# The down map of a squared-ReLU MLP as seven half-token products per chunk, and constant products ahead of two early waits

## The edit

The first 14 of the 16 down chunks are computed by a scheme of Strassen's kind. The block of two by two is: tokens in two halves of 64, hidden units in two blocks of 128, outputs in two halves of 512. Seven products of 64 stationary columns with 512 moving columns stand for the eight that such a block takes. Their left sides are sums of hidden blocks (`hidden_forms`, made on VectorE after each hidden group), their right sides sums of weight halves (`weight_forms`, three operations on VectorE for each chunk, up to three chunks ahead). Four banks collect the products, those for the lower and the upper 64 partitions in turn. After the 14th chunk, `swap_halves` on ScalarE and `join_forms` on VectorE put them together and add them to x. The last two chunks are computed as before, in other banks. The norm's factor now goes onto the hidden units, so it is spread over the partitions by a diagonal matrix and one product after the second up chunk. In the opening, five products with constants are issued ahead of the wait for the second early transfer, and five more ahead of the wait for chunk 0.

```diff
-OUT_BANKS = (6, 7, 5)
+OUT_BANKS = (0, 1, 2)
+FAST = FC // 2 - 2
+T_DEPTH = 3
...
+        forms = [sb(f"forms{i}", kb, [P, PAIRS * 2, 4, HD]) for i, kb in enumerate((128, 116))]
+        t_buf = [sb(f"t_buf{i}", 176 + 6 * i, [P, 3 * HN]) for i in range(T_DEPTH)]
...
-            for _ in range(WARM_UP):
-                pe.matmul(ps[:, 7, 0:P], mean_w[:, :], mean_w[:, :], start=True, stop=True)
+            def constant_products(count):
+                for _ in range(count):
+                    pe.matmul(ps[:, 7, 0:P], mean_w[:, :], mean_w[:, :], start=True, stop=True)
+            constant_products(WARM_UP)
...
                 for k in range(KC):
                     if k == KC // 2:
+                        constant_products(FILL)
                         pe.wait_ge(s_second, 16)
                     pe.wait_ge(s_raw, k + 1)
                     mm = pe.matmul(ps[:, 4, 0:CONV_IN], first_gate[k // 4][:, k % 4, :], h_raw[:, k, :], start=k == 0, stop=k == KC - 1)
                 mm.then_inc(s_gt0, 1)
+                constant_products(FILL)
                 pe.wait_ge(*landed(0))
...
                 pe.wait_ge(s_a, d // 2 + 1)
                 pe.wait_ge(*landed(i))
-                w = w_raw[i % SLOTS][:, :].rearrange("p (k n) -> p k n", k=2)
+                w = w_raw[i % SLOTS]
                 last = d == FC // 2 - 1
                 for cols, bank in zip(OUT_PIECES, OUT_BANKS):
                     for e in range(2):
-                        mm = pe.matmul(ps[:, bank, 0:cols.stop - cols.start], a_tr[:, 2 * d + e, :], w[:, e, cols],
-                                       start=d == 0 and e == 0, stop=last and e == 1)
+                        c0 = cols.start if e == 0 else D + (cols.start + HN) % D
+                        n = cols.stop - cols.start
+                        mm = pe.matmul(ps[:, bank, 0:n], a_tr[:, 2 * d + e, :], w[:, c0:c0 + n],
+                                       start=d == FAST and e == 0, stop=last and e == 1)
                     if last:
                         mm.then_inc(s_used, 1)
                 if not last:
                     mm.then_inc(s_used, 1)
+            def down_fast(i, d):
+                w, t = w_raw[i % SLOTS], t_buf[d % T_DEPTH]
+                f = forms[d // KC][:, d % KC, :, :]
+                a11, a12, a22 = a_tr[:, 2 * d, LO], a_tr[:, 2 * d + 1, LO], a_tr[:, 2 * d + 1, HI]
+                if d == 0:
+                    pe.wait_ge(s_rsb, 1)
+                pe.wait_ge(s_forms, d // 2 + 1)
+                pe.wait_ge(*landed(i))
+                pe.wait_ge(s_t, d + 1)
+                def product(bank, rows, lhs, rhs, first, last):
+                    return pe.matmul(ps[rows, bank, :], lhs, rhs, start=first, stop=last)
+                first, last = d == 0, d == FAST - 1
+                b11, t2, b22, b21 = (w[:, c0:c0 + HN] for c0 in range(0, CHUNK, HN))
+                t1, t3, t4 = (t[:, c0:c0 + HN] for c0 in range(0, 3 * HN, HN))
+                if d % 2:
+                    p6 = product(5, HI, f[:, 1, :], t2, d == 1, last)
+                    if last:
+                        p6.then_inc(s_bank, 1)
+                product(4, LO, a11, b11, first, last)
+                p7 = product(4, HI, f[:, 2, :], t3, first, last)
+                product(6, LO, f[:, 3, :], b22, first, last)
+                p5 = product(6, HI, f[:, 0, :], t1, first, last)
+                product(7, LO, a12, b21, first, last)
+                mm = product(7, HI, a22, t4, first, last)
+                if last:
+                    p7.then_inc(s_bank, 1)
+                    p5.then_inc(s_bank, 1)
+                if d % 2 == 0:
+                    mm = product(5, LO, f[:, 1, :], t2, d == 0, d == FAST - 2)
+                mm.then_inc(s_used, 1)
...
+                    if n == 1:
+                        pe.wait_ge(s_diag, 1)
+                        pe.matmul(ps[:, 4, 0:P], mean_w[:, :], rs_diag[:, :], start=True, stop=True).then_inc(s_rsT, 1)
                 if kind == "down":
-                    down(i, n)
+                    if n < FAST:
+                        down_fast(i, n)
+                    else:
+                        down(i, n)
...
+            def swap_halves():
+                act.wait_ge(s_bank, 1)
+                act.activation(b5_copy[:, :], ps[:, 5, :], ACT.Copy).then_inc(s_b5, 1)
+                act.wait_ge(s_r1, 1)
+                act.activation(y_base[LO, :], ps[LO, 4, :], ACT.Copy).then_inc(s_yb, 1)
+                act.activation(y_base[HI, :], r1[HI, :], ACT.Copy).then_inc(s_yb, 1)
+                act.activation(swapped[HI, :], r1[LO, :], ACT.Copy).then_inc(s_swap, 1)
+                act.wait_ge(s_ws, 1)
+                act.activation(swapped[LO, :], w_sum[HI, :], ACT.Copy).then_inc(s_swap, 1)
...
+                        act.wait_ge(s_rsq, 1)
+                        act.activation(rs_diag[:, :], ident[:, :], ACT.Copy, scale=stat[:, 7:8]).then_inc(s_diag, 1)
+                    if n == 1:
+                        act.wait_ge(s_rsT, 1)
+                        act.activation(rs_b[:, :], ps[:, 4, 0:P], ACT.Copy).then_inc(s_rsb, 1)
                     if n >= FG:
                         relu(n - FG)
+                if (kind, n) == ("down", FAST - 1):
+                    swap_halves()
...
+                step(dve.tensor_scalar(stat[:, 6:7], stat[:, 6:7], 1.0 / (D * D), EPS / D, ALU.mult, ALU.add))
+                dve.reciprocal(stat[:, 7:8], stat[:, 6:7]).then_inc(s_rsq, 1)
 
             def hidden(g):
 
                 dve.wait_ge(s_relu, g + 1)
+                if g == 0:
+                    dve.wait_ge(s_rsb, 1)
+                step(dve.tensor_tensor(a_pos[g % 2][:, :, :], a_pos[g % 2][:, :, :],
+                                       rs_b[:, :].unsqueeze(1).broadcast_to([P, 4, P]), ALU.mult))
                 dve.tensor_tensor(a_tr[:, 4 * g:4 * g + 4, :], ps[:, g % 4, :].rearrange("p (b t) -> p b t", b=4),
                                   a_pos[g % 2][:, :, :], ALU.mult).then_inc(s_a, 1)
+            def hidden_forms(g):
+                dve.wait_ge(s_a, g + 1)
+                a = a_tr[:, 4 * g:4 * g + 4, :].rearrange("p (d e) t -> p d e t", e=2)
+                f = forms[g // 4][:, 2 * (g % 4):2 * (g % 4) + 2, :, :]
+                s1, s2, s3, s4 = (f[:, :, j, :] for j in range(4))
+                a11, a12, a21, a22 = a[:, :, 0, LO], a[:, :, 1, LO], a[:, :, 0, HI], a[:, :, 1, HI]
+                step(dve.tensor_tensor(s1, a21, a22, ALU.add))
+                dve.tensor_tensor(s3, a11, a21, ALU.subtract)
+                step(dve.tensor_tensor(s2, s1, a11, ALU.subtract))
+                dve.tensor_tensor(s4, a12, s2, ALU.subtract).then_inc(s_forms, 1)
+            def weight_forms(d):
+                i = AT["down", d]
+                dve.wait_ge(*landed(i))
+                if d >= T_DEPTH:
+                    dve.wait_ge(*used("down", d - T_DEPTH))
+                w, t = w_raw[i % SLOTS], t_buf[d % T_DEPTH]
+                step(dve.tensor_tensor(t[:, 0:D], w[:, HN:HN + D], w[:, 0:D], ALU.subtract))
+                step(dve.tensor_tensor(w[:, HN:D], t[:, HN:D], w[:, 0:HN], ALU.add))
+                dve.tensor_tensor(t[:, D:D + HN], w[:, D + HN:CHUNK], w[:, HN:D], ALU.subtract).then_inc(s_t, 1)
+            def join_forms():
+                dve.wait_ge(s_b5, 1)
+                dve.wait_ge(s_bank, 2)
+                dve.tensor_tensor(r1[:, :], ps[:, 4, :], b5_copy[:, :], ALU.add).then_inc(s_r1, 1)
+                dve.wait_ge(s_bank, 3)
+                dve.tensor_tensor(w_sum[HI, :], ps[HI, 6, :], b5_copy[HI, :], ALU.add).then_inc(s_ws, 1)
+                dve.wait_ge(s_r1, 1)
+                step(dve.tensor_tensor(both[:, :], ps[:, 6, :], r1[:, :], ALU.add))
+                step(dve.tensor_tensor(x2[:, HN:], x2[:, HN:], both[:, :], ALU.add))
+                dve.wait_ge(*used("down", FAST - 1))
+                dve.wait_ge(s_yb, 2)
+                step(dve.tensor_tensor(y_base[:, :], ps[:, 7, :], y_base[:, :], ALU.add))
+                step(dve.tensor_tensor(x2[:, :HN], x2[:, :HN], y_base[:, :], ALU.add))
+                dve.wait_ge(s_swap, 2)
+                dve.tensor_tensor(x2[HI, :HN], x2[HI, :HN], swapped[HI, :], ALU.add)
+                step(dve.tensor_tensor(x2[:, HN:], x2[:, HN:], swapped[:, :], ALU.add))
...
-                        hidden(n - FG)
+                        g = n - FG
+                        hidden(g)
+                        if 2 * g < FAST:
+                            hidden_forms(g)
+                        if g == 5:
+                            weight_forms(0)
+                            weight_forms(1)
+                        if g == 6:
+                            weight_forms(2)
+                if kind == "down":
+                    if n + T_DEPTH < FAST:
+                        weight_forms(n + T_DEPTH)
+                    if n == FAST - 1:
+                        join_forms()
...
```

(41 more changed lines are left out.)

## The computation

```python
def reference(x, ...):
    h = _rmsnorm(x, norm1_g)
    q, k, v, conv_in, gate_logits = jnp.split(h @ w_in, splits, axis=-1)
    y_attn = _sliding_window_sink_attention(rope(norm(q)), rope(norm(k)), v, sinks) @ w_attn_out
    y_conv = _conformer_conv(conv_in, conv_w, conv_b, conv_norm_g, conv_norm_b, w_conv_out)
    merged = gates[:, :, 0] * y_attn + gates[:, :, 1] * y_conv
    x = x + merged @ w_out                                   # 1024 x 1024
    hn = _rmsnorm(x, norm2_g)
    x = x + jnp.square(jax.nn.relu(hn @ w_up)) @ w_down      # 1024 -> 4096 -> 1024
    return x
```

## Baseline

| what | value |
|---|---|
| median of 3 runs | 276.5 us (275.92 to 277.42) |
| the profiled execution: time, span of its slowest core | 277.72 us, 276.1 us |
| TensorE matmul busy | 266.8 us (97%) |
| VectorE busy | 111.2 us (40%) |
| ScalarE busy | 84.3 us (31%) |
| chain that ended last | PE 93%, DMA 4%, POOL 1% |

### One profiled run, no edit

The page is one execution under the profiler, slowest core; times in us unless marked ns, Lnnn a source line. Parts: engine busy times, 40 slices in busy tenths (PEclk is TensorE's granted clock), DMA queues, the critical chain, the costliest instruction groups (busy, mean ns, idle before and its releaser), DMA issues.

```text
span 276.1 us, 4481 instructions; the slowest of 8 cores (272.5 to 276.1 us)
## 1 busy us (share of the span) xinstructions
PE 266.8 (97%) x1848; PEld 187.4 (68%) x1848; DVE 111.2 (40%) x341; ACT 84.3 (31%) x205; POOL 7.5 (3%) x22
## 2 busy tenths in 40 slices
PE   7399999999999999999999999999999999999995
PEld 6399984445965544444444479999999866666663
DVE  1366878879999997556012110202020200000002
ACT  3136776943578792444000031101010100000000
POOL 2003022000000000000000000000000000000000
PEclk9869999999999999999999999999999999999999
DMA  7999999937999999999999999999999993000002
GB/s 173 237 324 342 342 308 310 300 136 228 297 342 322 337 337 336 345 342 326 351 330 345 329 350 325 318 338 333 333 339 336 319 304 141 2 0 0 0 0 76
DMA packets 10675, 72.87 MB, mean 264 GB/s; under 512 B 1184, under 2 KB 1440, under 8 KB 2208
## 3 DMA queue, kind: packets, MB, share of 16 engines
q1 hardware_dynamic: 10368, 71.35, 79.0%
q10 hardware_dynamic: 288, 1.25, 1.3%
HBM read 72.07 MB, written 0.52 MB: 263 GB/s over the span
## 4 chain that ended last, share of the span: by engine, by line
PE 93%; DMA 4%; POOL 1%; ACT 0%; DVE 0%; SPq 0%; issue 0%; DVEq 0%; ACTq 0%
PE ps L358 35%; PE ps L505 20%; PE ps L518 20%; PE ps L403 9%; DMA w_raw<-wts 4%; PE ps L387 2%; PE ps L440 2%; PE ps L469 1%; PE ps L454 1%; POOL x_sq_far L332 1%; PE ps L489 0%; PE ps L482 0%; PE ps L424 0%; ACT x_sq_far L632 0%; PE ps L385 0%
## 5 line engine op out<-in xcount | busy, mean ns | idle before, releaser
L358 PE MATMUL ps<-w_raw,h_t 128*128 128x512 f32 x128 | 57.1, 598 | 0.0
L505 PEld LDWEIGHTS ps<-hn_tr,w_raw 128*64 128x64 f32 x1024 | 55.9, 137 | 0.9 <-issue 0.9
L505 PE MATMUL ps<-hn_tr,w_raw 128*64 128x128 f32 x1024 | 56.3, 273 | 0.0
L518 PE MATMUL ps<-w_raw,a_tr 128*128 128x256 f32 (+1 forms) x192 | 55.4, 451 | 0.0
L949 DVE SCALAR_TENSOR_TENSOR y<-glu,early,y 128x128 f32<-128x128 f32 x180 | 51.3, 360 | 0.4 <-ACT y L659 0.4
L518 PEld LDWEIGHTS ps<-w_raw,a_tr 128*128 128x128 f32 x192 | 36.4, 190 | 18.7 <-issue 15.5
L358 PEld LDWEIGHTS ps<-w_raw,h_t 128*128 128x128 f32 x128 | 23.6, 190 | 28.8 <-issue 28.5
L403 PE MATMUL ps<-h_t,w_raw 128*128 128x158 f32 x192 | 26.4, 298 | 0.0
L403 PEld LDWEIGHTS ps<-h_t,w_raw 128*128 128x128 f32 x192 | 26.0, 190 | 0.5 <-issue 0.5
L1097 DVE TENSOR_TENSOR a_tr<-ps,a_pos 128x512 f32<-128x512 f32 x8 | 5.5, 692 | 46.2 <-ACT a_pos L790 46.2
L1170 DVE SCALAR_TENSOR_TENSOR x<-ps,stat,x 128x256 f32<-128x256 f32 (+1 forms) x3 | 1.7, 573 | 52.7 <-PE ps L518 52.6
(11 more groups left out here) (135 smaller groups left out, 175.1 us busy)
## 6 DMA issues: line engine op xcount, KB each, us to landing
w_raw<-wts SPq DMA_DIRECT2D x65, 1024.0 KB, 17.9
row<-rows ACTq DMA_DIRECT2D x1, 1096.0 KB, 13.3
early<-x_early SPq DMA_DIRECT2D x1, 733.5 KB, 8.1
early<-x_early SPq DMA_DIRECT2D x1, 576.0 KB, 4.3
w_raw<-wts SPq DMA_DIRECT2D x1, 512.0 KB, 11.0
x_own<-x SPq DMA_DIRECT2D x1, 512.0 KB, 4.7
x_far<-x_rest SPq DMA_DIRECT2D x1, 392.0 KB, 14.6
out<-x SPq DMA_DIRECT2D x1, 256.0 KB, 2.3
```

Of the source, the lines that this page charges most:

```text
L358: mm = pe.matmul(ps[:, b, :], lhs[:, k, t], w[:, k4, :], start=k == 0, stop=k == KC - 1)
L505: mm = pe.matmul(ps[e * HD:(e + 1) * HD, g % 4, b * P:(b + 1) * P], w[:, k4, c0:c0 + HD], hn_tr[:, k, :], start=k == 0 and b == 0, stop=k ...
L518: mm = pe.matmul(ps[:, bank, 0:cols.stop - cols.start], a_tr[:, 2 * d + e, :], w[:, e, cols], start=d == 0 and e == 0, stop=last and e == 1)
```

## Expected

The prediction took TensorE to bound the kernel throughout. From 276.5 us, less 5.8 (down map) and 2.0 (opening), plus 0.2 (norm's factor), it reached 268.9 in the likeliest case, 270.4 in the mean; it forecast 269.2 us, range 267.6 to 272.2.

## On the chip

The kernel now needs 2.5% less time.

The changed kernel takes 0.9746 of the time of the kernel before, with a 95% interval of 0.9694 to 0.9799: about 269.5 us for 276.5. The ratio rests on three executions of 269.4 to 270.2 us; in two more, of 288.2 us, a pair of cores ran at a mean clock of 0.93, and these are left out.

What follows compares the result with a forecast made beforehand.

Steps and rivals of the forecast that it cites:

- The down map: Down map: seven products for eight take a fast chunk from 3.46 to 3.03 us; 14 give 6.1 us, booked as 5.8.
- spreading the norm's factor over the partitions: After the second up chunk: the spread adds two short records, 0.2 us at most.
- The step that could have turned it round: Down map: if halves reading different streams don't overlap, a fast chunk costs 6.1 us, the kernel ends near 313 us; slower 0.05.
- VectorE's share: Down map: forming 2048 columns of weights per chunk takes at most 2.6 us plus some 0.1 us of waits, under 3.03.
- The last addition that puts the products together: End of the down map: the join fits under the last two chunks, 6.9 us.
- The term that was off: Opening: with constants in the early waits, 16 records take 2.4 instead of 4.8 us, a gain of 2.0 us.
- its likeliest case: Whole kernel with the opening's clock kept, 7 in 10: 276.5 - 5.8 - 2.0 + 0.2 = 268.9 us.
- Its weighted sum: Whole kernel, mean over clock kept or fallen: 276.5 - 5.8 - 0.7 x 2.0 + 0.3 x 0.5 + 0.2, stated as 270.4 us.

## Review

### Why the prediction was right, and where a term was off

The main cause of the gain is the eighth product that each of 14 down chunks no longer has, on a TensorE that never waits there. The down map shrank from 54.9 to 49.0 us, 5.9 us; the prediction booked 5.8. With the down map changed alone the kernel took 0.9804 of the time before (0.9774 to 0.9835), 5.4 us. The other half microsecond went where the prediction had booked 0.2 us at most, into spreading the norm's factor over the partitions: from the first product of the up map to the first of the down map the slowest core took 57.25 us for 56.78, and the others the same within 0.1 us. With an eighth product put back and every other part of the scheme kept, a chunk took 3.43 us at full clock, for 3.005 with seven and 3.46 before: 14 x 0.43 us is the gain.

The step that could have turned it round was the assumption that two products of 64 columns overlap even when they read different streams; the trace before had shown it only for a shared one, with 128 columns. It held. Two records start within 0.01 us of each other, and when all products were sent to one half of the array, the 14 chunks took 84.5 us for 42.2 at the same clock. Without the overlap the seven products would so have cost 42 us more than with it, and 36 us more than the eight whole ones of the kernel before (14 x 3.46 us).

VectorE's share was priced from one addition of 632 columns at no more than 2.6 us per chunk and 0.1 us of waits, under TensorE's 3.03. It measured 1.22 + 0.69 + 0.69 = 2.60 us, chunks following every 2.60 us where nothing held them, and TensorE never waited for it. VectorE: DVE Perf Modes in the Trainium skill (section The TRN2 errata) states a float32 addition as (N + 151) / 0.96 ns and gives 691 ns for 512 columns; the trace shows 691 to 694. Worked out by it, 1024 columns take 1224 ns, an estimate; the trace shows 1221. That VectorE was a real limit and not a formality was shown by doing the first of the three operations on each chunk's weights twice: a chunk then took VectorE's 3.85 us and the kernel 279.3 us, slower than before the change. The last addition that puts the products together ended at 262.98 us and VectorE then waited 1.25 us for TensorE, so that work lay under the last two chunks as said.

The term that was off is the opening. The prediction booked 2.0 us for the constants in its likeliest case, from the one core it looked at, whose 16 records with chunk 0 took 4.8 us where the full clock takes 2.5. The mean clock stayed up as forecast: of 96 core spans with the constants 5 had a lowered clock, of 136 without them 66. But the constants alone gave 1.0 us (ratio 0.9965, 0.9945 to 0.9984). On top of the changed down map they gave 1.6 us by the difference of the two ratios, 0.58%; the intervals of these ratios overlap, and the mean span of the slowest core went from 270.5 us (six executions) to 268.4 us (three), 2.1 us, so that there 2.0 us is not ruled out. What the prediction left out is what the constants cost where they fill no wait, 1.1 us for each of the two sets. With the constants alone the fastest core of an execution lost 1.2 us (271.2 to 272.4 us in the mean), the mean over the cores did not move (273.7 us both times), and only the slowest core was drawn in, from 275.8 to 274.8 us. The prediction had also not asked what holds the cores once the clock is cured. On the slowest core of the changed kernel it is a first group of eight records at half pace, 2.45 us, ahead of any added constant, and then the constants themselves: the second transfer's conversion began at 9.61 us and the products with it at 11.23 us, right behind the constants.

So the forecast of 269.2 us met the measured 269.5 us partly because small errors cancelled: 276.5 - 5.9 + 0.5 - 1.6 = 269.5, where its likeliest case had 276.5 - 5.8 + 0.2 - 2.0 = 268.9. Its weighted sum was also added up wrong: the terms give 276.5 - 5.8 - 1.4 + 0.15 + 0.2 = 269.65 us, not 270.4.

One belief that came only with the experiments was wrong: that the products must alternate between the halves. Issued one half after the other they took 44.6 us for 42.2, not the 73 to 84 that were expected.

### What to carry to other kernels

Where TensorE is the only limit of a stage and another engine idles beside it, a seven-product scheme in halves of the stationary side is worth an eighth of the products, provided both halves of the array have work and the sums on the other engine stay under the shortened time per chunk; price them before the change, since here 2.60 us of 3.01 were already taken. A wait between two chunks costs more than its own length there: when VectorE set the pace, the half that had three products instead of four stood idle until the next chunk was free to start. For a program whose time is that of its slowest core, look at the spans and clocks of all cores before crediting a repair seen on one: what it gives is what it takes off the slowest, less what it costs the core that becomes the slowest.

### What the runs showed of the hardware that was not expected

A product for one half of TensorE's columns can start ahead of products for the other half that were issued before it: with four products of the lower half in front, eight records, the first record of the upper half started together with the fifth. The halves so behaved as if each had a queue, and the order cost 2.4 us in 14 chunks, of which 1.7 us (four records of 0.43) is the lone start of the first.

Short idle stretches in the opening went before the falls of the clock. In the run with the down map changed alone, a core that waited 1.9 us ahead of its second four products and 1.9 us ahead of chunk 0 then ran from 14 to 18 us at 0.50 of its clock, 1.2 GHz, its eight records taking 2.47 us for 1.24; another core of that execution, which waited 0.4 us ahead of its first four products, 1.5 us ahead of the second and not at all for chunk 0, stayed at 2.4 GHz. The length of the waits alone does not decide it: a third core of that execution, with no wait ahead of its first four products and 2.1 us ahead of the second, ran these at 0.50 (2.45 us for 1.31), while in the profile before a core that waited 0.6 and 2.3 us at the same two places kept its clock. TensorE: Matmul & The Clock Gate in the Trainium skill (Part 1) describes this as a gate that idleness closes and activity opens; these rows agree in that the falls came behind waits, and that with constants in the waits 5 of 96 core spans had a lowered clock for 66 of 136.

On the chip where the clock was often held at 0.81, the eight cores had a mean granted clock of 0.89 to 0.93 from 248 to 290 us, in the down map, with both halves at work (eight products a chunk), and of 0.98 to 1.00 in the same stretch with all products on one half. That is two runs on one chip; whether the idle half is the reason was not tried.
